# State-space powers reloaded to two partitions of each 32 and copied across by VectorE, with kernel rows and the last table doubling moved later

## What was changed

The powers are stored once for each of two rows instead of twice, reloaded by four transfers to partitions 0 and 1 of each 32, and copied to the rest by two stream_shuffle instructions in chunk_weights. The kernel rows are made in two halves behind v_power(1) and v_power(2), the table's level 5 behind both chunk weights, and each pair of S1 jobs stands one projection job earlier.

```diff
@@ regions
-        coef = part(rest, 27136, 512).rearrange("p (g h r s) -> p g h r s", g=2, h=2, r=2)
+        coef = part(rest, 27136, 256).rearrange("p (g r s) -> p g r s", g=2, r=2)
...
-        Bn = part(qkT_flat, D, 1024).rearrange("p (r k c) -> p r k c", r=2, k=NDK)
-        Btmp = part(qkT_flat, 2 * D, 1024).rearrange("p (v k c) -> p v k c", v=2, k=NDK)
+        Bn = part(gT_flat, 2048, 1024).rearrange("p (r k c) -> p r k c", r=2, k=NDK)
+        Btmp = part(CT_flat, 1024, 1024).rearrange("p (v k c) -> p v k c", v=2, k=NDK)
@@ the list of steps of TensorE and ScalarE
             steps.append(("qkv", j // 2, j % 2))
-            if 2 <= j < 6:
-                steps += [("s1", 2 * (j - 2)), ("s1", 2 * (j - 2) + 1)]
+            if 1 <= j < 5:
+                steps += [("s1", 2 * (j - 1)), ("s1", 2 * (j - 1) + 1)]
@@ def table
-        def table(eng, d, link):
+        def table(eng, d, link, levels=range(1, 6)):
...
-            for k in range(1, 6):
+            for k in levels:
@@ ScalarE
             for t in range(CH):
-                act.dma_start(a["coef_rows"][t].rearrange("g h k n -> k (g h) n"),
-                              coef[32 * t:32 * t + 32].rearrange("p g h r s -> p (g h) (r s)")).then_inc(S["coef_stored"], 16)
+                act.dma_start(a["coef_rows"][t].rearrange("g k n -> k g n"),
+                              coef[32 * t:32 * t + 32].rearrange("p g r s -> p g (r s)")).then_inc(S["coef_stored"], 16)
...
                     act.wait_ge(S["coef_stored"], 16 * CH)
-                    back = a["coef_rows"].rearrange("t g h k n -> (t g h) (k n)").unsqueeze(1).to_broadcast([4 * CH, 8, 4096])
-                    act.dma_start(XW_flat, back).then_inc(S["coef_back"], 16)
+                    act.wait_ge(S["fb_zero"], 1)
+                    for t in range(CH):
+                        act.dma_start(XW_flat[32 * t:32 * t + 2, :],
+                                      a["coef_rows"][t].rearrange("g k n -> g (k n)")).then_inc(S["coef_back"], 16)
...
                 elif kind == "qk_square":
                     act.wait_ge(S["proj_copied"], JOB_QKV[2, i] + 1)
-                    if i == 0:
-                        act.wait_ge(S["fb_ready"], 1)
-                    else:
+                    if i == 1:
                         act.wait_ge(S["rin_done"], PIECES)
...
+                    if i == 4:
+                        act.wait_ge(S["fb_ready"], 2)
@@ VectorE
-            dve.wait_ge(S["fb_zero"], 1)
-            dve.wait_ge(S["bn_in"], 16)
-            f_re = PAR[:, 5, :].unsqueeze(2).to_broadcast([P, NDK, 16])
-            f_im = PAR[:, 6, :].unsqueeze(2).to_broadcast([P, NDK, 16])
-            for r, (p0, p1, op) in enumerate(((f_re, f_im, ALU.subtract), (f_im, f_re, ALU.add))):
+            def kernel_rows(r):
+
+                f_re = PAR[:, 5, :].unsqueeze(2).to_broadcast([P, NDK, 16])
+                f_im = PAR[:, 6, :].unsqueeze(2).to_broadcast([P, NDK, 16])
+                p0, p1, op = ((f_re, f_im, ALU.subtract), (f_im, f_re, ALU.add))[r]
+                dve.wait_ge(S["v_dense"], r + 2)
+                if r == 0:
+                    dve.wait_ge(S["fb_zero"], 1)
+                    dve.wait_ge(S["bn_in"], 16)
                 V.tensor_tensor(Btmp[:, 0], Bn[:, 0], p0, ALU.mult)
                 link(V.tensor_tensor(Btmp[:, 1], Bn[:, 1], p1, ALU.mult))
                 for g in range(2):
                     h = slice(HD * g, HD * g + HD)
                     ins = V.tensor_tensor(FB[h, r, :, g, :], Btmp[h, 0], Btmp[h, 1], op)
...
-            table(V, 0, link).then_inc(S["table_fwd"], 1)
+            table(V, 0, link, range(1, 5))
...
             def chunk_weights(d):
...
-                    dve.wait_ge(S["coef_back"], 16)
+                    dve.wait_ge(S["coef_back"], 16 * CH)
                     dve.wait_ge(S["bt_in"], 16)
+                half = part(XW_flat, 2048 * d, 2048)
+                link(V.stream_shuffle(half, half, [i // 16 for i in range(32)]))
...
             chunk_weights(0)
             chunk_weights(1)
+            table(V, 0, link, range(5, 6)).then_inc(S["table_fwd"], 1)
...
             softmax(0)
             v_power(1)
+            kernel_rows(0)
             scan(1, 0, NKK // 2)
             softmax(1)
             v_power(2)
+            kernel_rows(1)
             scan(1, NKK // 2, NKK)
             softmax(2)
@@ GpSimd
-            nc.gpsimd.memset(T_flat, 0.0).then_inc(S["fb_zero"], 1)
+            nc.gpsimd.memset(XW_T, 0.0).then_inc(S["fb_zero"], 1)
@@ TensorE, step "k"
-                    pe.wait_ge(S["fb_ready"], 1)
+                    pe.wait_ge(S["fb_ready"], 2)
```

More of the change, by code:

```diff
@@ L80, in build @@
         T_flat = take("ring", NKK * P)
+        XW_T = ring[:, cursor["ring"] - NKK * P - 2048:cursor["ring"]]
         masks = take("ring", TT * VW).rearrange("p (t n) -> p t n", t=TT)
@@ L355, in table @@
             t1, t2 = Etmp[:, d, 0], Etmp[:, d, 1]
[L356 to L359, removed]
-            for k in range(1, 6):
+            if levels[0] == 1:
+                eng.memset(Ec[:, :, 0:1], 1.0)
+                eng.memset(Es[:, :, 0:1], 0.0)
+                eng.tensor_copy(Es[:, :, 1:2], PAR[:, 1, ks].unsqueeze(2))
+                link(eng.tensor_copy(Ec[:, :, 1:2], PAR[:, 2, ks].unsqueeze(2)))
+            for k in levels:
                 lo, hi = 2 ** (k - 1), 2 ** k
@@ L405, in _ @@
             load_unit(1)
-            sp.dma_start(part(qkT_flat, D, 1024), a["b_nat"]).then_inc(S["bn_in"], 16)
+            sp.dma_start(part(gT_flat, 2048, 1024), a["b_nat"]).then_inc(S["bn_in"], 16)
             load_unit(2)
@@ L758, in _ @@
             link(V.tensor_tensor(c4, f_i, p_r, ALU.mult))
-            halves = lambda r: r.rearrange("p (g s) -> p g s", g=2).unsqueeze(2).to_broadcast([P, 2, 2, HD])
-            V.tensor_tensor(coef[:, :, :, 0, :], halves(c1), halves(c2), ALU.subtract)
-            link(V.tensor_tensor(coef[:, :, :, 1, :], halves(c3), halves(c4), ALU.add))
+            halves = lambda r: r.rearrange("p (g s) -> p g s", g=2)
+            V.tensor_tensor(coef[:, :, 0, :], halves(c1), halves(c2), ALU.subtract)
+            link(V.tensor_tensor(coef[:, :, 1, :], halves(c3), halves(c4), ALU.add))
             V.tensor_copy(PAR[:, 0:3, :], PCH[:, 12:17:2, P:160]).then_inc(S["coef_ready"], 1)
@@ L776, in _ @@
                     ins = V.tensor_tensor(FB[h, r, :, g, :], Btmp[h, 0], Btmp[h, 1], op)
[L777 to L780, removed]
-            table(V, 0, link).then_inc(S["table_fwd"], 1)
+                ins.then_inc(S["fb_ready"], 1)
+                dve.wait_ge(S["fb_ready"], r + 1)
+            table(V, 0, link, range(1, 5))
             def chunk_weights(d):
@@ L1567 @@
         del arrays[name]
-    aps["coef_rows"] = nc.dram_tensor("coef_rows", [CH, 2, 2, NDK, P], F32, kind="Internal").ap()
+    aps["coef_rows"] = nc.dram_tensor("coef_rows", [CH, 2, NDK, P], F32, kind="Internal").ap()
     for name, m in arrays.items():
```

## What the kernel has to compute

```python
h = _rmsnorm(x, norm1)
proj = h @ w_in                      # q, k, v, u and the gates
q, k = _rope(_rmsnorm(q, q_norm)), _rope(_rmsnorm(k, k_norm))
y_attn = _dilated_attention_mixer(q, k, v) @ w_attn_branch
# _s5_mixer, per direction, 32 groups of 64 states and 16 channels:
dt = exp(log_dt); mag = exp(lr * dt)
ab_re, ab_im = mag * cos(li * dt), mag * sin(li * dt)
f_re = (nr * lr + ab_im * li) / den;  f_im = (ab_im * lr - nr * li) / den
x_re = f_re * bu_re - f_im * bu_im;   x_im = f_re * bu_im + f_im * bu_re
s = associative_scan(a, x, reverse=(direction == 1))
y = y + s_re @ c_re - s_im @ c_im
...
x = x + mixed @ w_out
x = x + _moe(_rmsnorm(x, norm2), ...)
```

## Baseline

| | |
|---|---|
| median of 3 runs | 1222.85 us (1221.11 to 1222.92) |
| profiled execution | 1223.61 us, span 1221.7 us |
| TensorE, VectorE, ScalarE, GpSimd busy | 94%, 35%, 17%, 5% |
| store of the powers lands after (chain of waits) | 22.19 + 8.43 us |
| first rotation of a state, VectorE | starts 65.02 us |
| softmax 1 scaled (VectorE) / its transposes on TensorE | 136.25 + 0.62 us / 138.58 us |
| softmax 2 scaled (VectorE) / its transposes on TensorE | 146.74 + 0.62 us / 150.56 us |
| chain of waits by engine | PE 61%, DMA 33%, DVE 3%, ACT 1% |

### Its profile

How to read it: one execution, slowest core, us unless ns; L and a number is a source line. 1 busy time by engine, 2 the same in 40 slices (tenths; PEclk the granted TensorE clock), 3 DMA queues, 4 the chain that set the end, 5 groups by cost and what they waited for, 6 DMA issues and landing times.

```text
span 1221.7 us, 14759 instructions
## 1 busy us (share of the span) xinstructions
PE 1152.3 (94%) x5804; PEld 539.8 (44%) x5804; DVE 425.9 (35%) x826; ACT 213.7 (17%) x393; POOL 55.5 (5%) x70
## 2 busy tenths in 40 slices
PE   5899998999999999999989898999998989999997
PEld 5456887844434344333333343334343333333333
DVE  7969864443322222222222222222222222222222
ACT  3414444302111111111111111111110111111111
POOL 3830000002000000000000000000000000000000
PEclk9999998998999999999999999999999999999999
DMA  9833232768999999999999999999999999999994
GB/s 347 264 114 128 73 135 87 256 266 311 406 429 428 428 428 427 429 428 429 429 428 428 428 429 429 429 429 427 429 428 429 429 428 429 428 429 428 429 429 170
DMA packets 48145, 444.47 MB, mean 364 GB/s; under 512 B 7792, under 2 KB 9968, under 8 KB 23184
## 3 DMA queue, kind: packets, MB, share of 16 engines
q1 hardware_dynamic: 47392, 441.65, 87.0%
q10 hardware_dynamic: 720, 2.36, 0.8%
HBM read 442.68 MB, written 1.31 MB: 363 GB/s over the span
## 4 chain that ended last, share of the span: by engine, by line
PE 61%; DMA 33%; DVE 3%; ACT 1%; issue 0%; SPq 0%; ACTq 0%; DVEq 0%
PE bank L1415 25%; DMA ring<-w_gate_up 19%; DMA rest<-w_gate_up 12%; PE bank L1431 10%; PE bank L1262 5%; PE bank L1378 4%; PE bank L1385 4%; PE bank L1231 3%; PE bank L1311 2%; PE bank L1422 2%; DMA ring<-coef_rows 1%; PE bank L1305 1%; PE bank L1218 1%; PE bank L1252 1%; DMA coef_rows<-rest 1%; PE bank L1282 1%
## 5 line engine op out<-in xcount | busy, mean ns | idle before, releaser
L1415 PE MATMUL bank<-ring,rest 128*64 128x512 f32 x1536 | 356.5, 603 | 17.4 <-DMA ring<-w_gate_up 17.2
L1415 PEld LDWEIGHTS bank<-ring,rest 128*64 128x64 f32 x1536 | 109.4, 139 | 239.2 <-issue 195.1
L500 ACT ACTIVATE rest<-bank 128x256 f32<-128x256 f32 (+2 forms) x198 | 94.2, 492 | 536.1 <-PE bank L1422 326.6
L1431 PE MATMUL bank<-ring,rest 128*64 128x512 f32 x768 | 175.4, 598 | 0.0
L1415 PE MATMUL bank<-rest 128*64 128x512 f32 x512 | 127.4, 608 | 17.1 <-DMA rest<-w_gate_up 17.1
L1055 DVE COPY rest<-bank 64x512 f32<-64x512 f32 x32 | 21.9, 683 | 315.3 <-PE bank L1431 315.3
L1047 DVE CAST rest<-rest 96x64 bf16 x32 | 6.1, 191 | 312.0 <-PE bank L1415 312.0
L659 ACT ACTIVATE rest<-rest 64x512 f32<-64x512 f32 x64 | 40.0, 625 | 361.9 <-DVE rest L1030 361.9
L1378 PE MATMUL bank<-rest 128*128 128x128 f32 x548 | 96.8, 307 | 1.0 <-DVE rest L1020 1.0
L1378 PEld LDWEIGHTS bank<-rest 128*128 128x128 f32 x548 | 74.8, 199 | 46.4 <-issue 42.1
L1431 PEld LDWEIGHTS bank<-ring,rest 128*64 128x64 f32 x768 | 50.8, 136 | 88.8 <-issue 85.0
(11 more groups left out here) (252 smaller groups left out, 774.2 us busy)
## 6 DMA issues: line engine op xcount, KB each, us to landing
ring<-w_gate_up SPq DMA_DIRECT2D x96, 2048.0 KB, 25.5
ring<-w_down SPq DMA_DIRECT2D x48, 2048.0 KB, 28.7
rest<-w_gate_up SPq DMA_DIRECT2D x32, 2048.0 KB, 25.5
rest<-w_down SPq DMA_DIRECT2D x16, 2048.0 KB, 28.6
ring<-w_in SPq DMA_DIRECT2D x19, 1024.0 KB, 8.0
ring<-w_out SPq DMA_DIRECT2D x4, 1024.0 KB, 5.8
rest<-b_tr SPq DMA_DIRECT2D x1, 2048.0 KB, 16.9
ring<-coef_rows ACTq DMA_DIRECT2D x1, 2048.0 KB, 16.9
```

Source lines behind the costliest of these rows:

```text
L500: copy = lambda o, i, **k: nc.scalar.activation(o, i, ACT.Copy, **k)
L1415: ins = mm(banks[4 + ch][CAP * half:CAP * half + CAP, :], here[:, kt, CAP * b:CAP * b + CAP], slot(q, kt)[:, D * half + 512 * ch:D * half ...
L1431: ins = mm(banks[7][CAP * half:CAP * half + CAP, :], acT[:, kt, :], w[:, 512 * half:512 * half + 512], start=kt == 0, stop=kt == KT - 1)
```

## Expected

The prediction took TensorE and VectorE to share the path where the change acts. It summed 1222.9 + 1.7 (net early wait) + 2.3 (kernel rows) to 1226.8, rounded down for removed traffic to 1226.3 us, range 1220.5 to 1230.5.

## Timing with the edit

New time over old: 1.0077, so slower.

The changed kernel takes 1231.49 us (median of 4 runs, 1229.96 to 1232.46) beside 1222.88 us for the kernel before (4 runs, 1221.11 to 1223.80): a ratio of 1.0077, 95% interval 1.0065 to 1.0090, 8.6 us slower. Its profiled execution took 1232.46 us with a span of 1230.5 us.

What follows compares the result with a forecast made beforehand.

Steps and rivals of the forecast that it cites:

- the direction: Whole kernel: slower by over 0.2% at chance 0.57, within 0.2% at 0.26, faster by over 0.2% at 0.17.
- that TensorE would wait for the first rotation, and that one projection job would stand behind it: TensorE before S1 job 2: stands about 6 us with only one projection job (7.06 us) ahead of that job.
- the credit against it: TensorE: S1 job 3 ends near 64.9 us, before 70.3; one projection job fewer done, 7.1 us; net about +1.7 us.
- The landing of the reload: Reload of the stored powers, now 128 KB: guessed to land near 34 us instead of 47.5.
- VectorE's shuffles: VectorE after the landing: two shuffles of 2,048 columns at a guessed 2.2 us each, 4.4 us in the sum.
- VectorE's weights: VectorE's chunk weights ahead of the first rotation: called 17 us, entered in the sum as 16.3.
- The fifth table level: VectorE's last table level ahead of the first rotation: 7 us before beside GpSimd, about 5 alone.
- the two rotations: VectorE after about 59.7 us: two rotations add 4 us, so about 63.7 instead of 69.1.
- unhindered near 46: TensorE: the first S1 jobs start near 46 us without a wait.
- the kernel rows, +2.3 us: Rows, 2.8 us per half, before softmaxes 1 and 2, which had 1.7 and 3.2 us to spare: +2.3 us.
- the smaller reload: Store halves, reload moves 128 KB instead of 2 MB; first chunk weights had waited for the reload, 30.64 to 47.52 us.
- that the shift reaches the end: Waits run on over TensorE into the expert stage, fed by weights asked for as slots free, so the shift persists.

## Afterwards

### Why the prediction was wrong

**The forecast had the direction, not the size.** It said slower, 1226.3 us (1220.5 to 1230.5), a rise of 3.4 us; the kernel took 1231.49 us, 8.6 more than before and outside the range.

**Main cause: the order of TensorE's steps.** Each pair of S1 jobs (TensorE's matmuls for the chunk states) was moved one projection job earlier, while S1 job 2 needs the first rotation, which VectorE starts at 64.41 us, hardly sooner than before (65.02). So TensorE reached the end of S1 job 3 at 70.33 us, as before (70.34), but with three projection jobs done instead of four, and the missing 7.06 us were spent afterwards: the first gate job started at 116.03 instead of 109.17 us. With the S1 jobs alone put back to their places of before the changed kernel took 1224.31 us, a ratio to before of 1.0021 instead of 1.0077; the new order alone, put into the kernel before, took 1227.83 us beside 1221.63, ratio 1.0066. These two runs show it from both sides. Before, the S1 jobs stood behind more projection work that needed nothing from VectorE, and this work covered the wait.

**Right: that TensorE would wait for the first rotation, and that one projection job would stand behind it.** The prediction had both and counted 7.1 us for the job. It put this wait at about 6 us; it was 4.38.

**Wrong: the credit against it.** This is the step that failed. The forecast set the end of S1 job 3 at 64.9 us, 5.4 us sooner than before, which left a net of +1.7 us. There was no credit: the job ended at 70.33. The miss of 5.4 us is made up of these terms:

- The landing of the reload, guessed at 34 us; VectorE's first shuffle started at 37.82. The last of the four transfers was issued at 30.07 us and landed 7.63 us later, though all four together are 128 KB; 2 MB took 16.88 us before. This is 3.8 us, the largest term. In the Trainium skill, "DMA: Bandwidth & Descriptors", section "Why a DMA increments its semaphore by 16 and not by 1", the number of DMA engines that a transfer uses is the largest up to 16 that divides the slowest dimension of both sides, and from the ScalarE queue the lowest-numbered ones are taken. By that rule, an estimate and not a reading, a transfer of two rows runs on two engines, and all four on the same two. The slow landing would fit; no run here shows single engines or another split. The core's DMA engines were also busy with other loads meanwhile (share 0.96 and 1.04 in the windows 31 to 34 and 34 to 38 us). Why the landing was late stays open.
- VectorE's shuffles, guessed at 2.2 us, took 2.56 us each, 2.59 with the step to the next instruction: 0.8 us for two.
- VectorE's weights, 9.8 + 6.8 = 16.65 us. The forecast spoke of 17 us and added up 16.3: 0.35 us. The fifth table level took 4.76 us, not 5, which gives 0.2 us back.
- TensorE's clock, which the forecast left out: 0.6 us. S1 jobs 2 and 3 took 3.71 us together, at a granted clock of 0.57 from 66 to 70 us. At full clock the pair takes 2.08 us where nothing holds it up, but here job 3 would still have waited for the second rotation: in the kernel with the new order alone the pair ran from 65.33 to 68.45 us, 3.12 us, at a granted clock of 1.00.

The small rest is in the two rotations and the step from them to TensorE.

Another wait had been left out. The forecast had the first S1 jobs start "unhindered near 46"; TensorE stood for 5.29 us before them and they started at 50.37. From 50 to 56 us the granted clock was 0.50, the 1.2 GHz level, after this wait: S1 jobs 0 and 1 took 3.68 us and the third projection job 8.26, where at full clock such groups take 2.09 and 7.13 us. This didn't move S1 job 3, as all of it was over by 62.24 us and TensorE then waited for the first rotation until 66.62.

The windows of the two kernels, before first (columns: window, its length, busy time and instructions of PE, PEld, DVE, ACT and POOL, granted clock, DMA share, GB/s):

```profile
46.00:50.00 4.00, 4.00 (x10) 1.71 (x9) 2.46 (x2) 0.59 (x1) 3.92 (x3) 1.00 1.02 382
50.00:56.00 6.00, 2.82 (x7) 0.95 (x5) 5.97 (x4) 0.60 (x1) 5.92 (x3) 1.00 1.08 353
```

```profile
46.00:50.00 4.00, 0.00 (x0) 0.00 (x0) 3.96 (x3) 0.00 (x0) 3.92 (x3) 0.93 0.95 329
50.00:56.00 6.00, 5.63 (x67) 4.48 (x68) 5.96 (x5) 0.00 (x0) 1.43 (x1) 0.50 0.35 130
```

As a check on TensorE's whole stretch from its first projection job to the first gate job: waits grew from 4.96 to 9.67 us (+4.7), S1 jobs 0 to 3 and the projection job between them took 15.65 instead of 12.70 us (+3.0, the lower clock for the most part), and the stretch began 0.9 us sooner. That is +6.8 against the measured 6.86.

**Not weighed: what could have filled VectorE's idle time.** The fifth table level was put behind the weights. By the forecast's times (four levels done near 32.5, landing near 34) VectorE would have stood for some 1.5 us ahead of the landing; it stood for 6.16 us, and the level, 4.8 us, sat ahead of the first rotation instead. With that level alone back in its place the changed kernel took 1226.40 us (ratio 1.0043), and with the S1 jobs put back as well 1219.71 us beside 1221.63 (0.9986, interval 0.9975 to 0.9996).

**Nearly right: the kernel rows, +2.3 us.** Halves of 2.8 us ahead of softmax 1 and 2 were held against 1.7 and 3.2 us to spare; twice 2.8 less 3.2 is 2.4. They cost 2.86 us: from the first gate job to the transposes of softmax 2 TensorE took 44.08 us, and 41.23 before, and with the rows back ahead of the table it took 41.22. The waits of 1.32, 0.64 and 0.52 us that TensorE showed in this stretch are gone in that run. The kernel as a whole did not gain by it (1231.92 us), because GpSimd's table then ran beside VectorE's second weights and the first gate job came 2.4 us later.

**Valued too high: the smaller reload.** In the profile of the kernel before VectorE stood only 2.35 us for the 2 MB reload, as it had its own work until 45.2 us; in the execution profiled with the new order alone the same reload landed 13.9 us after its issue instead of 16.9, and VectorE did not wait at all. With the small reload and the shuffles alone, the kernel before took 1224.28 us beside 1221.76 (1.0019), since the landing gained 0.25 us at the weights and the second shuffle lay on the path.

**Right in the main: that the shift reaches the end.** 9.86 us at the mixer's output product became 8.8 us in the span. How the expert stage makes up the last 1 us wasn't tried.

The last sum of the forecast is 0.1 us off (1222.9 + 1.7 + 2.3 is 1226.9), which changes nothing.

### What to carry to other kernels

When a producer is made faster, a consumer's step may be moved forward only past work that the next dependent step can still spare: here S1 job 2 had one projection job less to cover the wait for its rotation, and 6.86 of that job's 7.06 us came back. Work put off to shorten one chain has to go where the engine is idle on that chain; look at the engine's next idle stretch (6.16 us here) before choosing the place. A smaller transfer gains only as much as its receiver really waited for it; look at more than one execution, as this wait was 2.35 us in one and nothing in another.

### What the runs showed of the hardware

- A transfer's time did not follow its bytes: 2 MB broadcast to 128 partitions took 16.88 us in one transfer (13.9 us in another execution), 128 KB in four transfers of two partitions 7.63 us from the last issue (6.34 and 7.70 us in two others).
- VectorE and GpSimd slow one another: VectorE's multiply of 2,048 columns took 3.33 us beside GpSimd's table and 2.28 us without. GpSimd's first multiply of 496 columns took 3.19 us beside the weights (in the changed kernel with the S1 jobs alone put back) and 1.05 us beside a shuffle (in the changed kernel), and the shuffles took 2.51 to 2.58 us in every run. The Trainium skill, "SBUF — State Buffer", section "Who interferes with whom", says that a VectorE instruction with two SBUF inputs contends with a GpSimd instruction that reads SBUF; the trace agrees. What had not been expected is that a delay of GpSimd moves this overlap onto other work of VectorE, as the run with the kernel rows first showed: 9.5 us for the second weights instead of 6.8 and 1.0 us more for the table level, against 2.2 us less for the first weights.
- After a wait TensorE's next groups can run at the lower clock too: after 3.12 to 9.24 us without a matmul S1 pairs took 2.86 to 3.95 us instead of 2.09. This costs time only where no later wait takes it up: 0.6 us on S1 jobs 2 and 3 of the changed kernel, nothing on S1 jobs 0 and 1, behind which TensorE had to wait anyway.
